# Mixture-of-experts stage: every expert gets a block of slots, and expert weights are fetched in a fixed order that starts before the routing tables

**Profile.** The page is one execution under the profiler, slowest core; times in us unless marked ns, Lnnn a source line. Parts: engine busy times, 40 slices in busy tenths (PEclk is TensorE's granted clock), DMA queues, the critical chain, the costliest instruction groups (busy, mean ns, idle before and its releaser), DMA issues. The chain is left out here.

```text
span 3021.6 us, 66448 instructions
## 1 busy us (share of the span) xinstructions
PE 2530.2 (84%) x23969; PEld 1392.1 (46%) x23970; DVE 1428.1 (47%) x2182; ACT 768.3 (25%) x1303; POOL 643.9 (21%) x630
## 2 busy tenths in 40 slices
PE   7899999854888888888577762999999999998855
PEld 2344555343877777777233331333333333333322
DVE  4445322475566555554567754333333333332346
ACT  0111111101333333333232320333223233232223
POOL 1100000043344433332233422101101001000053
PEclk8899999976999999999788976999999999999978
DMA  6344211202001111110754324667994479698677
GB/s 243 113 146 148 79 63 47 98 0 74 24 24 38 31 31 38 31 31 18 282 114 137 122 63 162 242 225 267 356 381 167 156 275 376 237 345 335 224 304 273
DMA packets 129012, 477.39 MB, mean 158 GB/s; under 512 B 15960, under 2 KB 49112, under 8 KB 108826
## 3 DMA queue, kind: packets, MB, share of 16 engines
q1 hardware_dynamic: 59018, 311.88, 28.8%
q0 software_dynamic: 27696, 101.56, 9.4%
q10 hardware_dynamic: 42080, 60.89, 5.3%
HBM read 383.48 MB, written 90.80 MB: 157 GB/s over the span
## 5 line engine op out<-in xcount | busy, mean ns | idle before, releaser
L2128 PE MATMUL ex_S<-ex_wgu,ex_xT 128*64 x1280 | 567.9, 597 | 8.5 <-DVE ex_wgu L2312 7.5
L336 PE MATMUL prj_acc<-early_hT,prj_w 128*128 128x512 f32 (+1 forms) x1024 | 411.7, 561 | 10.0 <-DVE early_hT L448 10.0
L2128 PEld LDWEIGHTS ex_S<-ex_wgu,ex_xT 128*64 128x64 f32 x1280 | 175.7, 138 | 373.4 <-issue 372.4
L2150 PE MATMUL ex_O<-ex_wd,ex_hidT 128*64 x640 | 301.7, 615 | 29.6 <-ACT ex_hidT L2188 22.4
L2152 PE MATMUL ex_O<-ex_wd,ex_hidT 128*64 128x512 f32 x640 | 302.0, 616 | 0.0
L336 PEld LDWEIGHTS prj_acc<-early_hT,prj_w 128*128 128x128 f32 x1024 | 193.4, 191 | 211.8 <-issue 195.8
L2200 ACT COPY ex_wd<-ex_wd 128x2048 f32 x80 | 152.0, 1900 | 530.2 <-issue 452.0
L2130 PE MATMUL ex_S<-ex_wgu,ex_xT 128*64 128x512 f32 x640 | 286.7, 602 | 0.0
L2130 PE MATMUL ex_S<-route_wgu,ex_xT 128*64 128x512 f32 x640 | 281.2, 592 | 0.0
L2329 DVE COPY ex_y<-ex_O 128x512 f32<-128x512 f32 x160 | 110.5, 691 | 250.9 <-PE ex_O L2152 250.9
L991 PE MATMUL sc_B<-sc_dd,sc_w 64*64 64x64 f32 x3200 | 184.9, 219 | 12.5 <-issue 7.0
(11 more groups left out here) (398 smaller groups left out, 4422.2 us busy)
## 6 DMA issues: line engine op xcount, KB each, us to landing
ex_wgu<-in_w_e_gu SPq DMA_DIRECT2D x63, 2048.0 KB, 8.5
ex_wd<-in_w_e_down SPq DMA_DIRECT2D x63, 1024.0 KB, 9.5
eslots<-ex_y ACTq DMA_DIRECT2D x80, 512.0 KB, 7.4
prj_wa<-in_w_ada POOLq DMA_DIRECT2D x16, 1024.0 KB, 5.1
eslots<-mg_zf SPq DMA_DIRECT2D x32, 512.0 KB, 8.9
prj_w<-in_w_in SPq DMA_DIRECT2D x27, 512.0 KB, 3.3
sc_rk<-u SPq DMA_DIRECT2D x80, 128.0 KB, 3.1
mod_w<-in_w_ada SPq DMA_DIRECT2D x4, 2048.0 KB, 12.6
```

The source lines that it names most:

```text
L336: mm = pe.matmul(acc[s][:, b:b + tn], w[s][:, k, :], hT[:, k, t0:t0 + tn], start=(k == 0), stop=(k == KD - 1))
L2128: pe.matmul(S[s][0:C, :], xT[s][:, k, 0:C], wgu[:, bass.ds(n % GU, 1), k, :].rearrange("p o f -> p (o f)"), start=(k == 0), stop=(k == KD ...
L2150: pe.matmul(bank[0:C, :], hidT[:, k, 0:C], wd[:, bass.ds(n % DN, 1), k, at].rearrange("p o d -> p (o d)"), start=(k == 0), stop=(k == 1))
```

**Timings so far.**

| what | value |
|---|---|
| time, median of 3 runs | 3021.61 us (3020.48 to 3024.0) |
| the profiled execution: its own time, and its span | 3023.2 us, 3021.6 us |
| mean granted TensorE clock | 0.928 of full speed |
| busy share of the span | PE 84%, DVE 47%, ACT 25%, POOL 21% |
| experts: first DMA (constants) issued, last matmul of gate and up starts | 1841.66 us, 2859.2 us |
| gate and up weights: fetches, size, median issue to landing | 63, 2048 KB, 8.5 us |
| 1902 to 1950 us: PE busy, DMA share | 47.57 of 48.00 us, 0.60 |
| 2600 to 2700 us: PE busy, DMA share | 99.15 of 100.00 us, 0.91 |
| 2720 to 2760 us: PE busy, DMA share | 35.49 of 40.00 us, 0.78 |
| 2760 to 2800 us: PE busy, DMA share | 35.92 of 40.00 us, 0.95 |

**Task.**

```python
def swiglu(t, wg, wu, wd):
    return (jax.nn.silu(t @ wg) * (t @ wu)) @ wd

scores = jax.nn.sigmoid((t @ w_router).astype(F32))
_, idx = lax.top_k(scores + e_bias.astype(F32), TOP_K)
sel = jnp.take_along_axis(scores, idx, axis=-1)
gate = (ROUTED_SCALE * sel / jnp.sum(sel, -1, keepdims=True)).astype(t.dtype)
# tokens sorted by expert, each expert's list padded to whole blocks; for each block:
y = swiglu(t_pad[tok], w_gate[e], w_up[e], w_down[e]) * g[:, None]
acc = acc.at[tok].add(y)
# result: acc + swiglu(t, w_s_gate, w_s_up, w_s_down)
```

**Modification.** An expert with no tokens now gets one block of slots (the block count is raised to at least 1), so there are 64 ordinals, and an expert's ordinal is its own number. The column ORDER goes, with the operations that filled it, the matmul that turned it, and SyncE's load of an entry for each fetch. The first four fetches of gate and up and the first three of down are issued ahead of the wait for the tables. The later ones no longer stand in branches on the number of experts in use. VectorE waits for the constants where it first uses them, and makes the first B copy of weights ahead of the slots of the tokens.

```diff
-        COLS = 5
-        ORDER, FREE_A, FREE_B, ORD_A, ORD_B = range(COLS)
+        COLS = 4
+        FREE_A, FREE_B, ORD_A, ORD_B = range(COLS)
@@ block.sync
-            sp.wait_ge(q["tab_ready"], 1)
 
             def load(o, s, ring, each, dst, src, used_a, used_b, sem):
-                e = entry(sp, ORDER, o, 0, NE - 1)
                 if not (isinstance(o, int) and o < ring):
                     free_a, free_b = (entry(sp, column, o - ring, 1, NPAIR) for column in (FREE_A, FREE_B))
                     sp.wait_ge(q[used_a], free_a * each)
                     sp.wait_ge(q[used_b], free_b)
                     sp.sem_inc(q["passed"], 1)
-                sp.dma_start(dst, src(e)).then_inc(sem[s], 16)
+                sp.dma_start(dst, src(o)).then_inc(sem[s], 16)
...
             LAG, FIRST = 2, DN + 2
-            for o in range(FIRST):
-                load_gu(o, o % GU)
+            for o in range(GU):
+                load_gu(o, o)
                 if o >= LAG:
                     load_d(o - LAG, o - LAG)
-            used = entry(sp, COLS, 1, TOPK, NE)
+            load_d(DN - 1, DN - 1)
+            sp.wait_ge(q["tab_ready"], 1)
+            load_gu(GU, 0)
             STEP = GU * DN
-            with sp.Fori(0, -(-(NE + LAG - FIRST) // STEP)) as i:
+            ROUNDS = (NE - FIRST) // STEP
+            with sp.Fori(0, ROUNDS) as i:
                 for n in range(STEP):
                     o = STEP * i + (FIRST + n)
-                    with sp.If(o < used):
-                        load_gu(o, (FIRST + n) % GU)
-                    with sp.If(o < used + LAG):
-                        load_d(o - LAG, (FIRST + n - LAG) % DN)
+                    load_gu(o, (FIRST + n) % GU)
+                    load_d(o - LAG, (FIRST + n - LAG) % DN)
+            for o in range(FIRST + STEP * ROUNDS, NE + LAG):
+                if o < NE:
+                    load_gu(o, o % GU)
+                load_d(o - LAG, (o - LAG) % DN)
@@ block.tensor
-            pe.matmul(T0[0:1, 0:P], tab[:, 4:5], ident[:], start=True, stop=True)
-            pe.matmul(T0[0:1, P:P + 2], ident[:, 0:1], tab[:, COLS:COLS + 2], start=True, stop=True).then_inc(q["tab_turned"], 1)
+            pe.matmul(T0[0:1, 0:2], ident[:, 0:1], tab[:, COLS:COLS + 2], start=True, stop=True).then_inc(q["tab_turned"], 1)
@@ block.vector
-            dve.wait_ge(q["const_in"], 16)
...
-            do(dve.tensor_scalar(some[:], nb[:], 0.0, None, ALU.is_gt))
+            do(dve.tensor_scalar(nb[:], nb[:], 1.0, None, ALU.max))
+            do(dve.memset(some[:], 1.0))
...
             do(dve.tensor_scalar(begin[:, 0:1], end[:, 0, NE - 1:NE], -1.0, None, ALU.add))
+            dve.wait_ge(q["const_in"], 16)
...
-            c.do(dve.tensor_reduce(tab[:, ORDER:ORDER + 1], before[:, 0], AX_X, ALU.add))
...
-            do(dve.tensor_scalar(tab[:, ORDER:ORDER + 1], tab[:, ORDER:ORDER + 1], float(NE - 1), None, ALU.min))
...
+            gu_copy(0, 0)
             do(dve.tensor_tensor(nb[:], end[:, 0], nb[:], ALU.subtract))
             do(dve.tensor_scalar(nb[:], nb[:], float(C), None, ALU.mult))
...
-            gu_copy(0, 0)
             gu_copy(1, 1)
```

More of the change, by code:

```diff
@@ L2289, in _ @@
             dve.wait_ge(q["tab_turned"], 1)
-            do(dve.tensor_copy(tabr[0:1, 4 * P:], T0[0:1, 0:P + 2]))
+            do(dve.tensor_copy(tabr[0:1, 4 * P:], T0[0:1, 0:2]))
             do(dve.tensor_copy(tabr[0:1, 0:4 * P], H[0:1, :]))
@@ L2297, in _, with gu_copy @@
             dve.tensor_copy(idx[:, 0:P], T1[:, 0:P]).then_inc(q["idx_ready"], 1)
+            def gu_copy(j, s):
+                n = ordinal(dve, ORD_B, j)
+                landed(dve, wgu_in, n)
+                wait(dve, "gu_sum", j - 2, 1, 1)
+                dve.sem_inc(q["passed"], 1)
+                dve.tensor_copy(wgu2[s][:], wgu[:, bass.ds(n % GU, 1)].rearrange("p o k f -> p (o k) f")).then_inc(q["gu_copied"], 1)
+            gu_copy(0, 0)
             do(dve.tensor_tensor(nb[:], end[:, 0], nb[:], ALU.subtract))
```

**After the run.** Run time went down by 0.82%.

The changed kernel took 2994.87 us (median of 5 runs, 2989.94 to 3004.76) against 3024.0 us before (5 runs, 3020.48 to 3031.15): a ratio of 0.9918, 95% interval 0.9893 to 0.9943. On a second chip it was 0.9927 (0.9907 to 0.9947).

A forecast was written before the change was run, and what follows sets the result against it. The experts were taken as bound by TensorE in most stretches, 80 pairs at 12.3 us. Start -3, late fetches -3 and added traffic +1 gave about 5 us less: 3016 us, range 3003 to 3038.

The forecast's parts named there:

- The start: Start of the experts' stage: early weights and earlier tables, less about 1 us given back by the gathers, net 3 us less.
- early weights: First gate and up matmul: no longer held by late weights, only by the gather's path, about 2.5 us less.
- an earlier start of the tables: Start of the experts: tables begin when the phase starts instead of at 1843.64, another 1.5 us less.
- gathers slowed a little: Start of the experts: both gathers now run beside the weights, giving back about 1 us.
- SyncE's own work: Late weight fetches, issued 2.7 us apart: without table entry and branch 1 us less each, a handful of waits, 3 us.
- The added block: 64th expert: 3 MB more traffic, perhaps 1 us; its block most likely falls into empty slots, costing TensorE nothing.
- the fear that two pairs of 12.3 us would open: If all 160 blocks are in use: two more pairs, 24.6 us more, about 3041 us; one chance in five.
- the new pairing: Small last experts: shifted pairing moves their waits either way by a few us.

**Why the prediction was wrong.**

The time was forecast to fall by about 5 us, to 3016 us; it fell to 2994.87 us, with a ratio of 0.9918 (0.9893 to 0.9943). The main cause is that two stalls of TensorE on late weights went: one in pairs 20 to 27, where SyncE's jump back to the start of the loop that issues the weight fetches had taken 9.2 us and now takes 2.5, and one in pairs 70 to 79, where the added block gave the late small experts better places. (The 80 pairs of blocks are numbered from 0, and a stretch of pairs is timed between VectorE's operations that open each pair's hidden part; an undisturbed pair takes 11.93 to 11.96 us.) In the two profiled executions these are 95.6 to 84.9 us and 127.0 to 113.6 us. In the first, TensorE stood still for 6.21 us before and then ran at half its clock for 4.3 us; after, it had no such wait. Taken alone, writing SyncE's loop out brought 0.9967 of the time before (0.9951 to 0.9984), and both together, without the fixed order or the early fetch, brought the 80 pairs to 952.4 us, as in the changed kernel (950.1 and 952.5).

- **The start: right.** It was put at 3 us less, from early weights, an earlier start of the tables and gathers slowed a little by the weights beside them. From the stage's first DMA to the first pair's hidden part it went from 45.7 us (46.3 to 47.2 in the three kernels made from it) to 43.2 and 42.9. With only the early fetch taken out of the changed kernel it was 48.0. Its parts came out near: 2.3 us came off between TensorE's transposes and its first matmul of gate and up (5.19 to 2.88 us), where 2.5 were forecast for the early weights, and 0.2 us off the time from the first DMA to the transposes (30.5 to 30.3 us), where the earlier tables less the slower gathers were put at 0.5. The tables began 1.9 us earlier; what took 1.7 of that back was not separated, and VectorE's first copy of weights, 2.50 us, now also stands ahead of the slots.
- **SyncE's own work: the mechanism was there, the term was mis-sized and its place missed.** The prediction took 1 us off each late fetch and counted a handful, 3 us. Each fetch did get faster by about that, from 2.7 us apart to 1.8 or 1.9 in the loop and 1.6 behind it. But with only the branches taken out of the kernel before, and the fetches a few tenths of a us closer, the time did not move (1.0008, 0.9993 to 1.0024). What counted was a single event, which the prediction did not look for: one turn of the loop, 8 to 9.5 us in every kernel whose loop still had the branches or the entries of the order table, 2.3 to 2.9 us where it had neither or was written out. This turn falls where the fetches of ten experts with one or two blocks each follow one another, at a DMA share of 0.94, so the down weights behind it came late and ScalarE, which copies them for TensorE, stood 14.49 us. A later turn, at fetch 41, was as slow (8.0 to 8.4 us against 2.3), and pairs 27 to 60 took no longer for it. The first is worth 4 to 8 us in pairs 20 to 27 (89.7 to 91.8 us in three kernels with the slow turn, 83.5 to 85.5 in the five without, the blocks being equal); the 95.6 us of the kernel before hold some 4 us more that these three do not show. The traces tie the slow turn to instruction packets on SyncE's queue in just that gap: 2 or 3 of them in each slow case, none in the quick ones. The changed kernel had none at all through two more turns (2121 to 2504 us).
- The Trainium skill, "Runtime: NRT & Kernel Launch", section "Instruction fetch mechanics", says that a taken branch to a target outside the two pages of instructions held forces a fetch of the target page before work goes on. By that rule, a loop short enough to have its start among the pages held and a written-out loop are both free of the wait; the traces agree, with 2.3 to 2.9 us at the place in question instead of 8 to 9.5.
- **The added block: the count was right, the price was wrong.** 80 pairs stayed 80, and the fear that two pairs of 12.3 us would open did not come true. But the prediction called the new pairing "a few us either way" and put it at nothing in its sum. With the added block alone pairs 60 to 79 went from 247.0 to 234.8 us in the trace, and the step of pair 71 from 20.09 to 11.94 us; it was 11.93 to 11.98 in every kernel with the block and 20.1 to 20.6 in the three without. On top of the written-out loop it took pairs 60 to 79 from 246.0 to 236.9 us. TensorE's idle time near the end, at a DMA share of 0.78 and 0.95, stood in the figures read before the prediction, which did not ask which expert's weights each waited for and where that expert would stand one block later.
- **The range.** Its low end, 3003 us, left no room for two stalls going at once. TensorE's idle time before was 8.7 us in pairs 20 to 27 (95.50 - 86.76) and 12.5 us in pairs 70 to 79 (127.00 - 114.52), of which the prediction took 3 us as within reach.

What stays open: the exact size of each share in the median. The block alone has a ratio of 0.9983 with an interval from 0.9963 to 1.0002, so 11 us at most, where its one trace shows 12; on top of the written-out loop the medians are equal (3010.05 and 3010.09 us), with intervals of some 5 us each way. The shift is thus shown by the traces of nine kernels, and not by the medians. The early fetch may be worth more than the 5 us of its trace: the kernel with everything else of the change, and the one with the block and the written-out loop, both came to 0.9959, against 0.9918 and 0.9927 for the whole change, 10 to 12 us by the ratios, with intervals of some 6 us on each of them. That the length of the loop's body is what makes the turn slow is argued from the instruction packets and was not tried by itself.

**What to carry to other kernels.**

Where an engine that issues fetches runs a loop, look at the gap at each turn and at the packets of its instruction queue, and ask what is in flight there; a turn that takes 6 us more is free, as at fetch 41, until it lands where the transfers behind it are already close to late, as at fetch 17. Where work is laid out by counts, moving everything by one place is not neutral: find the stall, name the fetch it waits for, and place that fetch's user anew before calling the shift small. The sum of an engine's waits for a transfer is a poor price for them: it grew here from 46.6 to 55.8 us while the stage got 23 us shorter.

**What the runs showed of the hardware.**

The jump back in SyncE's loop of 24 weight fetches came with a gap of 8 to 9.5 us in four kernels, with 2 or 3 packets of instructions, some 8 KB each (63 packets, 0.52 MB), on its queue in that time; a straight run of the same fetches passed the same place in 2.3 to 2.4 us, and a loop without branches and order entries in 2.5 to 2.9 us, with no packet. TensorE's granted clock was 0.95 and 0.93 of full speed over the two stretches in which it waited for weights, and 1.00 and 0.98 over the same pairs where it waited less. Right behind a wait of 6.21 us it was 0.50, the 1.2 GHz level, for 4.3 us, with matmuls of 1.06 instead of 0.59 us. So a stall costs more than its own idle time: in pairs 20 to 27, 3.8 us of longer busy time came on top of 6.8 us of idle time.
